# A transformer block with 32 experts on 8 cores: the last pair of experts combined by column halves, a third of its adds on GpSimd

### Which function is being tuned?

```python
    def expert_block(args):
        xi, e = args
        return (jax.nn.silu(xi @ w_g[e]) * (xi @ w_u[e])) @ w_d[e]
...
    y = jnp.zeros((T + 1, D), jnp.float32).at[buf_tok].add(yb.astype(jnp.float32) * buf_gate[:, None])[:T]
...
        x = x + hierarchical_moe(h2, w_router_group[l], b_router_group[l], w_router_expert[l],
                                 b_router_expert[l], w_expert_gate[l], w_expert_up[l], w_expert_down[l])
```

### What was edited?

The last pair's sixteen units are taken half 0 of all eight tiles first, then half 1, and down's half 1 of the last expert is put between unit 7 and unit 8. The units rotate through three pairs of banks (4-5, 6-7, 0-1). Every third unit (2, 5, 8, 11, 14) is copied from PSUM to a buffer by ScalarE and added to x1 by GpSimd; VectorE adds the other eleven. The copy of down's half 1 of the last expert goes to ScalarE. The weights of down are laid by column halves, so that each half of it waits for one buffer. The output is stored by half tiles of 1024 columns, sixteen stores instead of eight. All other units keep their place and order.

```diff
+        tmpY = [cv(T2 + 8 * KB + i * 4 * KB, 4 * KB) for i in range(2)]
...
+            if ex == NEXP:
+                return [((2 * p, 2 * p + 1), j, hf) for hf in range(2) for j in range(8)]
+            return [((2 * p, 2 * p + 1), (ex % 2) * 4 + j, hf) for j in range(4) for hf in range(2)]
...
+        def by_pool(n):
+            return n % 3 == 2
...
+            for n, (xs_, j, hf) in enumerate(units_of(NEXP)):
+                if by_pool(n):
+                    k = n_pool(n)
+                    e.wait_ge(s_acc, LAST)
+                    e.wait_ge(s_cpy, k + 1)
+                    e.tensor_tensor(out=x1[:, j, hf * 1024:(hf + 1) * 1024], in0=x1[:, j, hf * 1024:(hf + 1) * 1024], in1=tmpY[k % 2], op=ALU.add).then_inc(s_accp, 1)
...
-            for i in range(8):
-                e.wait_ge(s_acc, 16 * 15 + 2 * (i + 1))
-                e.dma_start(out=out_d[i * 128:(i + 1) * 128, :], in_=x1[:, i, :]).then_inc(s_out, 16)
-            e.wait_ge(s_out, 128)
+            for n, (xs_, i, hf) in enumerate(units_of(NEXP)):
+                if by_pool(n):
+                    e.wait_ge(s_accp, n_pool(n) + 1)
+                else:
+                    e.wait_ge(s_acc, n_dve(n) + 1)
+                e.dma_start(out=out_d[i * 128:(i + 1) * 128, hf * 1024:(hf + 1) * 1024], in_=x1[:, i, hf * 1024:(hf + 1) * 1024]).then_inc(s_out, 16)
+            e.wait_ge(s_out, 256)
...
+            def down(ex, hf):
+                w3 = slot8[w8slot(4 + hf)].rearrange("p (k n) -> p k n", k=4)
+                if hf == 0:
+                    e.wait_ge(s_AT, ex + 1)
+                e.wait_ge(s_w8[w8slot(4 + hf)], w8_count(ex, 4 + hf))
...
+                for fc in range(4):
+                    for nn in range(2):
+                        t = e.matmul(ps[:, 2 * hf + nn, :], AT[ex % 2][:, fc, :], w3[:, fc, nn * 512:(nn + 1) * 512], start=(fc == 0), stop=(fc == 3))
+                t.then_inc(s_dn, 1)
...
-            for pair, j in slices(NEXP):
-                for hf in range(2):
-                    combine(NEXP, pair, j, hf)
+            last = units_of(NEXP)
+            for n in range(16):
+                if n == 8:
+                    down(NEXP - 1, 1)
+                if n == 0:
+                    e.wait_ge(s_Aa, NEXP)
+                elif n == 1:
+                    e.wait_ge(s_SgT, NEXP)
+                elif n == 2:
+                    e.wait_ge(s_Y0, NEXP)
+                elif by_pool(n):
+                    e.wait_ge(s_cpy, n_pool(n))
+                else:
+                    e.wait_ge(s_acc, n_dve(n - 3) + 1)
+                combine(NEXP, n, (4, 6, 0)[n % 3], *last[n])
...
+            for n in range(16):
+                if n == 8:
+                    e.wait_ge(s_dn, 2 * NEXP)
+                    e.activation(out=Yb[(NEXP - 1) % 4][:, 1024:2048], in_=psf(2, 2), func=AF.Copy).then_inc(s_Y1, 1)
+                if by_pool(n):
+                    k = n_pool(n)
+                    e.wait_ge(s_cm, LAST + n + 1)
+                    if k >= 2:
+                        e.wait_ge(s_accp, k - 1)
+                    e.activation(out=tmpY[k % 2], in_=psf(0, 2), func=AF.Copy).then_inc(s_cpy, 1)
...
-            for pair, j in slices(NEXP):
-                for hf in range(2):
-                    add_out(pair, j, hf)
+            for n, unit in enumerate(units_of(NEXP)):
+                if not by_pool(n):
+                    add_out(NEXP, n, (4, 6, 0)[n % 3], *unit)
...
-    wx[:, 4:6] = f(w_expert_down[0]).reshape(32, 2, 2, 128, 2048).transpose(0, 1, 3, 2, 4).reshape(32, 2, 128, 4096)
+    wx[:, 4:6] = f(w_expert_down[0]).reshape(32, 4, 128, 2, 1024).transpose(0, 3, 2, 1, 4).reshape(32, 2, 128, 4096)
```

More of the change, by code:

```diff
@@ L307, in build @@
         s_acc = sem("moe_acc")
+        s_cpy = sem("moe_last_copy")
+        s_accp = sem("moe_acc_pool")
         s_out = sem("out_store")
@@ L359, in build, with units_of, unit_base, units_end @@
         out_order = [3, 4, 5, 6, 7, 0, 1, 2]
-        def slices(ex):
+        def units_of(ex):
             if ex < 2:
                 return []
+            p = ex // 2 - 1
             if ex == NEXP:
[L368 to L373, removed]
+                return [((2 * p, 2 * p + 1), j, hf) for hf in range(2) for j in range(8)]
+            return [((2 * p, 2 * p + 1), (ex % 2) * 4 + j, hf) for j in range(4) for hf in range(2)]
+        def unit_base(ex):
+            return sum(len(units_of(x)) for x in range(ex))
+        def units_end(ex, hf):
+            return unit_base(ex + 1) + hf - 1
+        LAST = unit_base(NEXP)
+        def by_pool(n):
+            return n % 3 == 2
+        def n_pool(n):
+            return sum(by_pool(x) for x in range(n))
+        def n_dve(n):
+            return LAST + n - n_pool(n)
         def pool_program(e):
@@ L763, in pair_free @@
                 else:
-                    e.wait_ge(s_acc, slice_end(ex - 1, hf))
+                    e.wait_ge(s_acc, units_end(ex - 1, hf))
             def gather(ex, hf):
@@ L778, in gateup @@
             def gateup(ex):
-                units = [(pair, j, hf) for pair, j in slices(ex) for hf in range(2)]
+                units, done = units_of(ex), 0
                 e.wait_ge(s_Xe, 2 * ex + 2)
@@ L796, in gateup @@
                             t.then_inc(s_gu, 1)
-                        if k % 4 == 3 and units:
-                            combine(ex, *units.pop(0))
+                        if k % 4 == 3:
+                            while done < len(units) * (2 * j + k // 4 + 1) // 8:
+                                combine(ex, done, 2 * units[done][2], *units[done])
+                                done += 1
                     if ex == 0 and j == 1:
@@ L829, in combine @@
-            def combine(ex, pair, j, hf):
-                if j % 4 == 0:
+            def down(ex, hf):
[3 more added lines that the diff above has]
+                e.wait_ge(s_w8[w8slot(4 + hf)], w8_count(ex, 4 + hf))
+                if ex + 1 < NEXP:
+                    e.wait_ge(s_Xe, 2 * (ex + 1) + hf + 1)
+                else:
+                    e.wait_ge(s_acc, units_end(ex, hf))
+                for fc in range(4):
+                    for nn in range(2):
+                        t = e.matmul(ps[:, 2 * hf + nn, :], AT[ex % 2][:, fc, :], w3[:, fc, nn * 512:(nn + 1) * 512], start=(fc == 0), stop=(fc == 3))
+                t.then_inc(s_dn, 1)
@@ L831, in combine @@
+            def combine(ex, n, bank, experts, j, hf):
+                if n < 2 or (ex == NEXP and j == 0):
                     e.wait_ge(s_Y0 if hf == 0 else s_Y1, ex)
-                k = 16 * pair + 2 * j + hf
-                if k >= 2:
+                k = unit_base(ex) + n
+                if ex < NEXP and k >= 2:
                     e.wait_ge(s_acc, k - 1)
                 for nn in range(2):
[L836 to L839, removed]
+                    c0 = hf * 1024 + nn * 512
+                    for x in experts:
+                        t = e.matmul(ps[:, bank + nn, :], SgT[x % 8][:, j, :], Yb[x % 4][:, c0:c0 + 512], start=(x == experts[0]), stop=(x == experts[-1]))
@@ L851, in tensor_program @@
                     gather(ex + 1, 1)
-                down(ex)
-            for pair, j in slices(NEXP):
-                for hf in range(2):
-                    combine(NEXP, pair, j, hf)
+                down(ex, 0)
+                if ex + 1 < NEXP:
+                    down(ex, 1)
+            last = units_of(NEXP)
[10 more added lines that the diff above has]
+                    e.wait_ge(s_cpy, n_pool(n))
+                else:
+                    e.wait_ge(s_acc, n_dve(n - 3) + 1)
+                combine(NEXP, n, (4, 6, 0)[n % 3], *last[n])
         def scalar_program(e):
@@ L1270, in XeT_out, with add_out @@
                 e.tensor_copy(XeT[ex % 2][:, hf * 8:(hf + 1) * 8, :], psf(2 * hf, 2).rearrange("p (c s) -> p c s", c=8)).then_inc(s_Xe, 1)
-            def add_out(pair, j, hf):
-                e.wait_ge(s_cm, 16 * pair + 2 * j + hf + 1)
-                e.tensor_tensor(out=x1[:, j, hf * 1024:(hf + 1) * 1024], in0=x1[:, j, hf * 1024:(hf + 1) * 1024], in1=psf(2 * hf, 2), op=ALU.add).then_inc(s_acc, 1)
+            def add_out(ex, n, bank, experts, j, hf):
+                e.wait_ge(s_cm, unit_base(ex) + n + 1)
+                e.tensor_tensor(out=x1[:, j, hf * 1024:(hf + 1) * 1024], in0=x1[:, j, hf * 1024:(hf + 1) * 1024], in1=psf(bank, 2), op=ALU.add).then_inc(s_acc, 1)
             onehot_Sm(0)
@@ L1283, in vector_program @@
             for ex in range(NEXP):
-                units = [(pair, j, hf) for pair, j in slices(ex) for hf in range(2)]
+                units, done = units_of(ex), 0
                 for q in range(8):
-                    if units:
-                        add_out(*units[q])
+                    while done < len(units) * (q + 1) // 8:
+                        add_out(ex, done, 2 * units[done][2], *units[done])
+                        done += 1
                     if ex + 1 < NEXP and q < 4:
@@ L1300, in vector_program @@
```

(11 more changed lines are left out.)

### What does the profiler show before the change?

How to read it: one execution, slowest core, us unless ns; L and a number is a source line. 1 busy time by engine, 2 the same in 40 slices (tenths; PEclk the granted TensorE clock), 3 DMA queues, 4 the chain that set the end, 5 groups by cost and what they waited for, 6 DMA issues and landing times.

```text
span 2121.9 us, 33006 instructions; the slowest of 8 cores (2108.3 to 2121.9 us)
## 1 busy us (share of the span) xinstructions
PE 1876.4 (88%) x12926; PEld 1044.5 (49%) x13092; DVE 887.5 (42%) x1364; ACT 458.4 (22%) x710; POOL 260.6 (12%) x496
## 2 busy tenths in 40 slices
PE   4899899888999999999997788888898898988986
PEld 2444454565444444444476445545554555544552
DVE  4711021221272220212255455555566555665555
ACT  4642004775242011010042101101111111111110
POOL 0001001000110111100101111111111111111110
PEclk9999899999999999999999999999999999999998
DMA  9999969999999999989999999999999999999996
GB/s 268 211 119 126 124 98 121 125 124 117 152 109 152 138 137 139 139 157 217 130 129 147 191 210 202 200 209 209 212 215 214 210 216 212 217 215 220 218 213 226
DMA packets 70373, 370.64 MB, mean 175 GB/s; under 512 B 9456, under 2 KB 9584, under 8 KB 54512
## 3 DMA queue, kind: packets, MB, share of 16 engines
q0 software_dynamic: 63600, 330.37, 93.2%
q1 hardware_dynamic: 6624, 38.16, 5.3%
HBM read 615.99 MB, written 82.84 MB: 329 GB/s over the span
## 4 chain that ended last, share of the span: by engine, by line
PE 51%; DMA 37%; issue 5%; DVE 4%; ACT 1%; POOL 1%; DVEq 0%; SPq 0%; ACTq 0%; POOLq 0%
DMA arena<-wx 35%; PE ps L664 10%; PE ps L510 5%; PE ps L694 5%; PE ps L679 5%; PE ps L794 4%; PE ps L491 3%; PE ps L545 3%; PE ps L608 3%; PE ps L839 2%; PE ps L580 2%; DMA arena<-xp 2%; PE ps L562 1%; PE ps L716 1%; PE ps L775 1%
## 5 line engine op out<-in xcount | busy, mean ns | idle before, releaser
L1274 DVE TENSOR_TENSOR arena<-arena,ps 128x1024 f32<-128x1024 f32 x256 | 312.0, 1221 | 197.3 <-PE ps L839 195.3
L794 PE MATMUL ps<-arena 128*128 128x512 bf16 x993 | 271.3, 393 | 116.3 <-DMA arena<-wx 111.5
L839 PE MATMUL ps<-arena 128*128 128x512 bf16 x1022 | 273.3, 391 | 4.1 <-DVE arena L1274 2.5
L775 PE MATMUL ps<-arena 128*128 128x128 bf16 x4096 | 241.5, 220 | 4.8 <-DVE arena L1256 3.3
L775 PEld LDWEIGHTS ps<-arena 128*128 128x128 bf16 x4096 | 233.4, 98 | 5.4 <-issue 5.4
L794 PEld LDWEIGHTS ps<-arena 128*128 128x128 bf16 x1024 | 98.5, 100 | 256.5 <-issue 157.3
L664 PE MATMUL ps<-arena 128*128 128x512 bf16 x1004 | 223.1, 382 | 1.7 <-issue 0.4
L428 POOL DMA_DIRECT2D arena<-wx x242 | 128.8, 542 | 675.4 <-PE ps L826 365.3
L839 PEld LDWEIGHTS ps<-arena 128*128 128x128 bf16 x1024 | 101.7, 100 | 136.6 <-issue 25.6
L664 PEld LDWEIGHTS ps<-arena 128*128 128x128 bf16 x1024 | 100.5, 98 | 123.1 <-issue 4.4
L1270 DVE CAST arena<-ps 128x1024 bf16<-128x1024 f32 x64 | 78.4, 1225 | 158.1 <-PE ps L775 158.1
(11 more groups left out here) (178 smaller groups left out, 1881.8 us busy)
## 6 DMA issues: line engine op xcount, KB each, us to landing
arena<-wx POOLq DMA_DIRECT2D x242, 512.0 KB, 21.8
wb<-wx POOLq DMA_DIRECT2D x71, 1024.0 KB, 28.8
arena<-wb POOLq DMA_DIRECT2D x71, 1024.0 KB, 25.3
arena<-wd POOLq DMA_DIRECT2D x104, 512.0 KB, 17.0
arena<-xo SPq DMA_DIRECT2D x16, 1024.0 KB, 12.3
arena<-xp SPq DMA_DIRECT2D x8, 1024.0 KB, 20.2
out<-arena SPq DMA_DIRECT2D x8, 1024.0 KB, 6.1
arena<-g1B SPq DMA_DIRECT2D x1, 1024.0 KB, 10.4
```

The costliest lines, as they stand in the source:

```text
L775: t = e.matmul(psG[:, cc * 128:(cc + 1) * 128], h2[:, j, c_ * 128:(c_ + 1) * 128], Sm[:, j, :], start=(j == 0), stop=(j == 7))
L794: t = e.matmul(ps[:, bank, :], XeT[ex % 2][:, c_, :], w3[:, k, :], start=(c_ == 0), stop=(c_ == 15))
L839: t = e.matmul(ps[:, 2 * hf + nn, :], SgT[x % 8][:, j, :], Yb[x % 4][:, n * 512:(n + 1) * 512], start=(q == 0), stop=(q == 1))
L1274: e.tensor_tensor(out=x1[:, j, hf * 1024:(hf + 1) * 1024], in0=x1[:, j, hf * 1024:(hf + 1) * 1024], in1=psf(2 * hf, 2), op=ALU.add).then_i ...
```

### How fast was the old version?

| | |
|---|---|
| time, median of 2 runs | 2129.29 us (2126.18 to 2132.39) |
| time of the profiled execution | 2123.43 us |
| its span, slowest core | 2121.9 us |
| spans of the 8 cores | 2108.3 to 2121.9 us |
| TensorE matmul busy | 1876.4 us (88%) |
| VectorE busy | 887.5 us (42%) |
| ScalarE busy | 458.4 us (22%) |
| GpSimd busy | 260.6 us (12%) |
| chain that ended last | TensorE 51%, DMA 37%, issue 5%, VectorE 4% |

### What did the forecast say?

The last 40 us were to gain: compute's last add at 2109.5 instead of 2114.7, but the stores, near their own limit, would end at 2117.5, 4.5 us off. Forecast 2125 us, between 2119 and 2131.

### Faster or slower?

About level: a run takes 0.39% more time than it did.

| | before | after |
|---|---|---|
| median time | 2125.27 us (37 runs) | 2134.05 us (38 runs) |
| ratio to before | | 1.0039, 95% interval 1.0022 to 1.0056 |
| profiled execution | 2123.43 us | 2134.63 us |
| its span, slowest core | 2121.9 us (core 6) | 2133.1 us (core 2) |
| spans of the 8 cores | 2108.3 to 2121.9 us | 2117.1 to 2133.1 us |

The kernel became slower, by 0.39% or about 8 us (0.0039 x 2125). The ratio leaves out disturbed executions of both kernels; the medians contain them.

What follows compares the result with a forecast made beforehand.

Steps and rivals of the forecast that it cites:

- the rate of the stores: Last stores: 8.39 MB from 2094 on, 2 us start-up and some 375 GB/s, ending near 2118; 2117.5 taken, 4.5 us off.
- The first add, 2.2 us earlier: Tail start: eight down matmuls (3.1 us) and ScalarE's copy (about 1.0 us) put the first add near 2092.4, not 2094.6.
- TensorE's eight units of 0.86 us: Tail on TensorE: sixteen units of 0.86 us, within 16.8 us including down's second half and its copy, to about 2108.
- Down's second half with its copy: Mid-tail on TensorE's chain: second half of the down projection at 1.7 us and about 1.3 us for its copy.
- Eleven adds on VectorE, five on GpSimd: Tail adds: VectorE keeps eleven, 13.8 us instead of 20, so TensorE's chain becomes as long.
- the forecast's way of ending slower: Tail: GpSimd adds of 4.5 us or more, last stores queued behind, kernel ends at 2131; slower by over 2%: chance 0.01.
- The sum: Tail compute: TensorE done at about 2108, last add at 2109.5, five microseconds before the 2114.7 of the kernel before.
- The expert loop, given nothing: Loop before the tail: unchanged but for down waiting for half its weights at a time; no gain, load stream sets it.

### Why was the prediction wrong?

The forecast was 2125 us, 4.5 us under the 2129.3 us then known, with a range of 2119 to 2131. Measured: 2134.05 us against 2125.27 us, slower by 0.39% (0.22 to 0.56%). The direction was wrong. The 2129.3 us stood on two executions and was 4 us too high; against the kernel before, a gain of 4.5 us was forecast and a loss of about 8 us came.

**Main cause.** The kernel became slower because its output stores, cut into column halves, lost bandwidth. The step that failed is the rate of the stores: the forecast had the 8.39 MB of output leave at some 375 GB/s, cut in pieces or not. No row gave that figure; the two windows of the tail gave 347 and 326 GB/s. The change cuts each tile's store into two column halves, each 128 pieces of 4 KB at a step of 8 KB in HBM. On the slowest core the stores moved 257 GB/s for 32.6 us, where the kernel before moved 364 GB/s for 22.9 us. The time from the last add to the last byte went from 5.7 to 13.4 us (medians of the cores), while the last byte came 6.7 us later, counted from the last product of gate and up. With the changed kernel's output written to HBM without gaps, and nothing else altered, 4 KB packets over 270 ns fell from 23-35% of all to at most 1%, that time fell to 7.3 us, and the kernel took 1.0000 times the kernel before (0.9981 to 1.0019). In another timing, with the two side by side, the changed kernel took 1.0021 times the kernel before (1.0008 to 1.0034), and the one without gaps and without GpSimd's adds 0.9984 times (0.9964 to 1.0004). So it is the addresses, not the packet size or the number of stores. The kernel before with only its stores cut into half tiles showed 10 to 39% of slow packets and 8.9 us from the last add to the last byte, so the rest of the change isn't needed for slow packets; that cut alone cost no time that can be shown (ratio 1.0009, 0.9995 to 1.0023), and why the whole change loses more stays open. The forecast took the rate of whole 8 KB rows for half rows.

The Trainium skill, in "DMA: Bandwidth & Descriptors", section "Latency and other measured facts", reports a loss of the same kind for copies between HBM tensors whose rows stand at a large power-of-two pitch (103 GB/s at a pitch of 4 MiB, 214 GB/s once the pitch was padded by 4 KiB) and calls channel aliasing an inference. Its pitches are 512 KiB and more; here the step is 8 KB, and the drop to 170-200 GB/s was seen at it, so this case's trace is like it in kind, at a far smaller step, and only while the neighbour stored too. Why the addresses collide isn't shown by any run here.

**The neighbour core.** The forecast treated a core's stores by themselves. In the kernel before a core stored at some 345 GB/s while its neighbour stored, and went up to some 420 GB/s within 1 us of the neighbour's end (cores 2, 5 and 6). The Trainium skill, in "HBM Reference", section "Specifications (TRN2)", says that the two cores of an HBM domain share its bandwidth, about 358 GB/s each when both stream; the level of some 345 agrees. With gaps the level with a neighbour falls to 170-200 GB/s in spells, which the two cores of a pair have at the same time: in the changed kernel 33% of the packets sent during the neighbour's stores were slow, and 0.8% of those sent outside them. In a second profile of the changed kernel, two neighbours that began to store 0.1 us apart drained for 18 us and two that began 12 us apart for 7 us. By how much two neighbours are apart was not chosen by anyone, so the size of the loss is in part luck.

**The first add, 2.2 us earlier.** The mechanism holds, its size was too large. On the slowest core the first add began 8.6 us behind the last product of gate and up; the forecast had 7.3 us, the kernel before 9.5 us. TensorE's granted clock was 0.50 through the first half of down, so its eight matmuls took 3.57 us, and 0.51 through the first 4.6 us of the combine. 0.5 is the lower of its two levels, 1.2 GHz; it had mostly stood idle for the 3.7 us ahead of down, while VectorE made the product and ScalarE copied the transposed one. The forecast's 3.1 us was half of down's 6.20 us in the kernel before, where the clock was 0.50 in the first 3.1 us and 0.66 in the second, so the first half was the dearer one there already.

**TensorE's eight units of 0.86 us.** This is the other mis-sized term. The first eight took 9.4 us (2095.54 to 2104.97) instead of 6.9 us, as nearly three of them were run at 1.2 GHz. The 0.86 us was read from a stretch at full clock. In the second profile of the changed kernel one core (7) was granted 1.00 from the first unit on, and there down's second half began 7.1 us behind the first unit. Down's second half with its copy took 3.0 us, as forecast, and the second eight with the last VectorE add 8.6 us against 8.4 us.

**Eleven adds on VectorE, five on GpSimd.** A GpSimd add took 2.36 us, about half of the 4.5 us that the forecast's way of ending slower needed (five such adds in series and the last stores queued behind them); that isn't what happened. The Trainium skill, in "GPSIMD Engine Reference", section "Elementwise — side-by-side cycle accounting", has 4497 ns for 2048 float32 elements, by estimate 2.25 us for the 1024 here, and the trace, with 2.36 us, agrees. But the last unit by GpSimd, behind a ScalarE copy of 1.03 us, ended 1.5 us after VectorE's last (2118.0 and 2116.5). With the output without gaps and all sixteen adds on VectorE the last add stood at 27.9 us, as with GpSimd (28.0 us). Where the first units ran at TensorE's lower clock, the first eight took up to 9.3 us with or without GpSimd's share; and VectorE alone ended the second eight only 0.2 us later, as the three pairs of banks brought its pace from 1.25 to 1.14 us.

**The sum.** The last add was forecast 24.4 us behind the last product (2109.5 less 2085.1) and stood at 29.1 us on the slowest core: 0.4 us to the first combine, 2.5 us in the first eight units, 0.2 us in the rest and 1.5 us for GpSimd. Against the 29.6 us of before the compute gained under 1 us, and the stores lost 7.7 us. So even with the output written without gaps the forecast gain didn't come.

**The expert loop, given nothing.** Neither proved nor disproved. In the two profiles the tails account for 6.7 us; some 3 us more lie in a later start of the tail. The kernel before with the down weights laid by column halves alone took 1.0009 times the kernel before (0.9980 to 1.0038), too wide to place them. The start also moves without any edit: 2082.4 us and 2087.1 us in two profiles of the changed kernel. In a second timing the whole change cost 0.21% (0.08 to 0.34%, or 1.7 to 7.2 us), which the tail alone can fill. The forecast also had no expert weight loaded any more in the last 40 us; on the slowest core the last one landed at 2086.2 us, well ahead of the first store packet at 2098.2 us, so nothing hung on it.

### What carries over to other kernels?

When a store is cut so that it can start earlier, give the output a layout in which the pieces have no gaps, or keep the rows whole as the kernel before did: the time from the last compute to the last byte is a stage of its own, and here it lost 7.7 us where the compute gained 0.7 us. Take a rate only from transfers with the same addresses and with the neighbour core active, and the price of a matmul from a stretch with the clock that the new place will have. Before work is moved to another engine, see whether the busy one waits between its instructions: with a third pair of PSUM banks VectorE's adds came 0.11 us closer together, and GpSimd's third of the adds brought the last add no more than 0.2 to 1 us forward.

### What did the runs show of the hardware?

- 4 KB packets to pieces 8 KB apart took 159 ns in some stretches and 360 to 390 ns in others, the slow ones almost only while the neighbour stored too (33% of the packets then, 0.8% otherwise). Without gaps their median over any microsecond stayed at or under 220 ns on all eight cores. 8 KB packets to whole rows took 309 ns alone and mostly 360 to 400 ns beside a storing neighbour.
- The slow packets came in spells of 1 to 8 us with full speed in between, at the same time on both cores of a pair, and depended on the offset of the two cores, though not in order of it: 0.1 us apart 46-54% slow, 2.4 us apart 13-16%, 7.6 us apart 36%, 12 us apart 1-2%. Which rows collide stays open.
- A GpSimd add of 128x1024 float32 took 2.34 to 2.37 us in every instance, with VectorE and the stores running beside it, and VectorE's adds beside it stayed at 1.22 us. The view of GpSimd's adds on core 2:

```profile
L456 POOL TENSOR_TENSOR arena<-arena x5: 2345/2364/2371, 2101.7 to 2115.7; 128x1024 f32<-128x1024 f32 x5
```
